# Scan angles, taps and the rounding of one weight piece in another order, in a hybrid S5 and attention layer on eight cores

**Trace summary.** One profiled execution on the slowest core, in us unless ns is written; L12 is line 12 of the kernel. 1 busy time (PEld: TensorE's weight loads), 2 busy tenths in 40 slices (PEclk: granted clock), 3 DMA queues, 4 the chain that ended last, 5 costly groups with the idle time before them and its releaser, 6 DMA issues. The chain is left out here.

```text
span 489.0 us, 5937 instructions; the slowest of 8 cores (476.5 to 489.0 us)
## 1 busy us (share of the span) xinstructions
PE 429.0 (88%) x2111; PEld 298.7 (61%) x2112; DVE 354.2 (72%) x565; ACT 240.9 (49%) x421; POOL 148.9 (30%) x158
## 2 busy tenths in 40 slices
PE   2999999997999999889594999899898899199994
PEld 1778677776888878668442475565486694044441
DVE  3727999798357788867837579897687949959552
ACT  5457854677465534311235533635425649657221
POOL 0005108122334242477699900081000113300000
PEclk9999999997999999999976999999998859589998
DMA  8896655467476312040292136053132334500061
GB/s 223 259 337 220 210 189 198 130 219 242 143 273 242 129 44 86 0 173 1 86 89 87 13 59 199 1 89 96 64 87 43 66 108 145 220 0 0 2 187 72
DMA packets 29605, 61.54 MB, mean 126 GB/s; under 512 B 14744, under 2 KB 16568, under 8 KB 28152
## 3 DMA queue, kind: packets, MB, share of 16 engines
q1 hardware_dynamic: 29576, 61.16, 41.8%
HBM read 55.12 MB, written 4.59 MB: 122 GB/s over the span
## 5 line engine op out<-in xcount | busy, mean ns | idle before, releaser
L878 PE MATMUL past_acc<-past_w_hi,past_x_hi 128*128 128x512 f32 x256 | 106.2, 415 | 11.5 <-DVE past_w_lo L735 9.4
L878 PE MATMUL past_acc<-past_w_hi,past_x_lo 128*128 128x512 f32 x256 | 101.4, 396 | 0.0
L878 PE MATMUL past_acc<-past_w_lo,past_x_hi 128*128 128x512 f32 x256 | 101.2, 395 | 0.0
L1232 PE MATMUL own_acc<-all_weights 128*128 128x512 f16 x312 | 74.8, 400 | 5.3 <-PEq L265 5.3
L539 DVE TENSOR_TENSOR past_x_lo<-all_weights,past_x_hi 128x1024 fp32r<-128x1024 f32 x32 | 41.3, 1292 | 45.0 <-ACT past_x_hi L412 44.8
L878 PEld LDWEIGHTS past_acc<-past_w_hi,past_x_hi 128*128 128x128 f32 x256 | 49.3, 192 | 22.6 <-DVE past_x_lo L539 11.7
L412 ACT CAST past_x_hi<-all_weights 128x1024 fp32r<-128x1024 f32 x32 | 33.4, 1044 | 54.6 <-PE past_acc L878 32.4
L1232 PEld LDWEIGHTS own_acc<-all_weights 128*128 128x128 f16 x312 | 31.8, 104 | 44.4 <-issue 13.2
L878 PEld LDWEIGHTS past_acc<-past_w_hi,past_x_lo 128*128 128x128 f32 x256 | 48.9, 191 | 10.8
L878 PEld LDWEIGHTS past_acc<-past_w_lo,past_x_hi 128*128 128x128 f32 x256 | 49.2, 192 | 9.6
L245 ACT ACTIVATE all_weights<-all_weights,all_gain_scaled 128x256 f16<-128x256 f32 x56 | 25.9, 502 | 48.0 <-DVE all_top L233 27.0
(11 more groups left out here) (309 smaller groups left out, 757.6 us busy)
## 6 DMA issues: line engine op xcount, KB each, us to landing
all_weights<-in_x_t SPq DMA_DIRECT2D x32, 512.0 KB, 5.9
all_weights<-in_x_tok SPq DMA_DIRECT2D x32, 512.0 KB, 4.9
all_weights<-in_w SPq DMA_DIRECT2D x7, 1024.0 KB, 6.6
all_weights<-in_w_out SPq DMA_DIRECT2D x1, 2560.0 KB, 11.2
past_u<-in_w SPq DMA_DIRECT2D x4, 512.0 KB, 7.8
own_cos<-in_x_tok SPq DMA_DIRECT2D x4, 512.0 KB, 8.8
out<-own_sin SPq DMA_DIRECT2D x8, 256.0 KB, 2.0
all_weights<-in_w_out SPq DMA_DIRECT2D x1, 1536.0 KB, 7.0
```

The lines of the kernel that those rows point to most:

```text
L878: last = nc.tensor.matmul(acc[:, t % 3, :], x[:, t % 3, k, :], w[:, k, :], start=m == 0, stop=m == len(steps) - 1)
L1232: last = nc.tensor.matmul(out, w[:, k, c0:c0 + P], x[:, k, :], start=m == 0, stop=m == last_step)
```

**Timings so far.**

| | before |
| --- | --- |
| device time, median of 3 runs | 495.02 us (492.06 to 496.23) |
| profiled execution, its own time | 490.81 us |
| its span on the slowest core (core 2) | 489.0 us |
| spans of the other cores | 476.5 to 484.4 us |
| busy TensorE | 429.0 us, 88% |
| busy VectorE | 354.2 us, 72% |
| busy ScalarE | 240.9 us, 49% |
| busy GpSimd | 148.9 us, 30% |
| granted TensorE clock, mean on core 2 | 0.934 |

**Reference program.**

```python
z = rmsnorm(x, norm_g) @ w_in                      # x: (1, 4096, 1024)
u, g_ssm, q, k, v, g_attn = split(z)
s_t = A * s_(t-1) + B u_t                          # S5: 32 groups of 16 channels, 64 complex states each,
y = Re(C s) + D * u                                #     A = exp(dt * (lam_re + i lam_im)), associative scan
y = gelu(y); y = y * sigmoid(y @ glu_w + glu_b)
o = attention(q, k, v)                             # window of two chunks of 64, sinks, T5 bias, 8 heads, 2 kv heads
h = x + concat(y * silu(g_ssm), o * silu(g_attn)) @ w_out
out = rmsnorm(h, final_norm_g)
```

**Patch.** On VectorE, the first rounding of the angles goes in front of `move_taps`, and `prepare(6)` (scale and low half of piece 6) goes behind the second rounding and the difference. On ScalarE, the copies of projection 9 and of drive 0 go in front of `piece_hi` of piece 6, and the square and the two sines go in front of all of these. TensorE, GpSimd and the DMA queue are as before.

```diff
@@ block.scalar
                     nc.scalar.copy(w_in[:, 4 * n:4 * n + 4, :].rearrange("p g c -> p (g c)"), y_ps[:, n % 2, :]).then_inc(in_moved, 1)
-                self.piece_hi(act, 6)
-                move(9)
-                move_drive(0)
-                move(10)
-                move_drive(1)
 
                 act.wait_ge(angle, 1)
                 nc.scalar.activation(cos[:, :, :], sin[:, :, :], ACT.Sin, scale=math.pi).then_inc(half_sin, 1)
                 act.wait_ge(half_sin, 1)
                 nc.scalar.activation(cos[:, :, :], cos[:, :, :], ACT.Square)
                 nc.scalar.activation(sin[:, :, :], sin[:, :, :], ACT.Sin, scale=6.2831845).then_inc(trig, 1)
+                move(9)
+                move_drive(0)
+                self.piece_hi(act, 6)
+                move(10)
+                move_drive(1)
                 move(11)
                 move_drive(2)
@@ block.vector
                 prepare(5)
+                whole_turns(0)
                 move_taps()
-                whole_turns(0)
                 first_state()
-                prepare(6)
                 whole_turns(1)
                 nc.vector.tensor_tensor(sin[:, :, :], sin[:, :, :], cos[:, :, :], SUB).then_inc(angle, 1)
+                prepare(6)
                 v.wait_ge(trig, 1)
```

**Forecast.** VectorE and ScalarE were taken to set the pace, with TensorE waiting for piece 6 at projection 11. A delay of 2.9 to 4.2 us, taken as 4.0, on 495.0 gave 499.0 us, range 494.5 to 503.0.

**Effect.** Slower: a run takes 1.3% more time than it did.

The changed kernel took 498.77 us (median of 4 runs, 498.01 to 499.64) against 493.54 us before (490.56 to 496.23, 4 runs): a ratio of 1.0127 with a 95% interval of 1.0073 to 1.0181. The medians lie 5.2 us apart. The median before is of four runs, one more than the 495.02 us above. Ratios in this document are of the fast runs alone, without those in which one die is granted a lower clock, while the medians are of all runs, so a ratio need not be the quotient of two medians.

The account below looks back on a forecast made before the run.

Parts of the forecast that it names:

- Projection 11: On TensorE, waiting for piece 6: starts at 343 to 344.3 instead of 337.82; work up to the turns ends 2.9 to 4.2 us later.
- The stall of the taps: On VectorE, the taps' diagonal and sum fall beside GpSimd's earlier operations: taps near 324.9 us instead of 317.8.
- the sum: Forecast time: 495.0 us before plus a 4.0 us shift from the later projection 11, giving 499.0 us.
- The clock at projection 11: On TensorE, turns may run faster without idle time before them, projection 11 slower after one; roughly cancelling, no sizes given.
- No slack behind it: VectorE and TensorE chain behind the turns: no slack seen, so the 4.0 us shift goes to the end.
- the later stretches of low clock: On TensorE, later in the kernel: no term in the 4.0 us; shorter only in the faster case of 492.5 us.
- The other side: Faster case: stalls vanish, copies never bind, later low-clock stretches shorten, earlier scan carries through; near 492.5 us, no separate chance.

**Why the prediction was right.**

**Main cause.** Projection 11 on TensorE needs piece 6 of the weights, and the change put the rounding of piece 6 behind the sines on ScalarE. The low half of piece 6 was whole 35.0 us after that of piece 5 instead of 26.8; TensorE stood idle for 3.46 us and began projection 11 at 35.1 instead of 28.3; the first scanned quarter was summed at 50.4 instead of 45.0 (positions in this part are in us from the mark, the end of the low half of piece 5, on a core with a typical clock where no other is named). With piece 6 rounded in its old place and the copies of projection 9 and of drive 0 back in front of the sines, the early rounding of the angles kept, the time was that of the kernel before: 492.62 against 492.00 us. The two were put back together; that it is piece 6 for which TensorE waits is read from the trace.

**The stall of the taps.** The prediction said that the product and the sum of the taps, two operations with SBUF inputs, would wait behind GpSimd, so that the taps would be whole at 15.4 instead of 8.3 and the Toeplitz copies at about 29.5. The taps came at 15.6, the copies at 29.7. The product alone took 5.07 us instead of 0.67. Without these two operations (and so without the term D u) the changed order took 489.02 us, ratio 0.9965 to the kernel before: with the angles rounded early, the stall is what turned a small gain into the loss. But it costs only where something that TensorE needs stands behind it: with piece 6 in front, the same stall of 5.13 us cost nothing. And it is not the only way to the loss: with the angles rounded late again and the taps whole at 8.3, but piece 6 still behind the sines, the time was 501.12 us.

**Projection 11.** The prediction had it start at 33.5 to 34.8; it started at 35.0 on the slowest core and 35.1 on the typical one. For its 4.0 us the sum had taken about 34.6.

**The clock at projection 11: the term that was mis-sized.** The prediction said that faster turns (the products that turn the scanned state back) and a slower projection 11 would roughly cancel. From the start of the turns to the first sum it took 1.1 us instead of 2.1; projection 11 rose from 5.34 to 7.46 us (7.73 on the slowest core). So 2.1 us were lost against 1.0 gained. With 15 extra products in the idle time projection 11 took 5.35 us, the first sum came 2.1 us sooner, and the kernel stood at 1.0055 instead of 1.0127 (intervals that overlap). The shift at the first sum was thus 5.4 us, not 4.0: about 1.1 us of the difference is clock, the rest the later start of projection 11.

**No slack behind it.** The shift of 5.4 us at the first sum was 4.9 at the last on a typical core (82.4 and 77.5). There that step held.

**What the sum did not have.** The prediction put the later stretches of low clock at nothing. Behind the last sum the changed kernel ran about 13 us at half clock (1.2 GHz, a granted clock of 0.50) on all eight cores (52.5 us up to the output projection instead of 47.4 on a typical core); before, only three cores did. Typical cores so lost 10 us in the profiled executions (134.9 and 124.9). The measured time is that of the slowest core, and the slowest core of the kernel before already had this half clock. That of the changed kernel, core 5, had one more fall, between the first and the last sum (stretch, length, busy us and instructions of PE, PEld, DVE, ACT and POOL, granted clock, DMA share, GB/s):

```profile
368.49:378.49 10.00, 8.24 (x40) 6.02 (x40) 6.69 (x16) 1.49 (x3) 0.00 (x0) 0.68 0.31 55
378.49:388.49 10.00, 10.00 (x46) 8.54 (x46) 9.19 (x17) 5.94 (x9) 0.00 (x0) 0.50 0.15 20
```

The granted clock is 0.68 and 0.50 in these 20 us, 60 to 80 us from the mark, and the last sum is at 88.6 instead of the 82.4 of typical cores. The slowest cores of the two profiled executions stand 8.1 us apart at the output projection (139.5 and 131.4), the medians of the times 5.2 us. Six products in front of the third block of scores took the half clock behind it away: 495.36 us for the change, 489.35 us for the kernel before, still 6.0 us apart.

**How much of the hit was luck.** The order and its waits were foreseen; that 499.0 us lay within 0.3 us of the measured 498.77 is partly luck. The forecast started from 495.02 us and added 4.0; the four runs before have a median of 493.54, and the medians moved by 5.2. The starting value was 1.5 us too high and the added term 1.2 us too low. As a share, the forecast was 0.8% slower and the measured ratio 1.27%: the outcome lies in the class that had been given a chance of 0.35 (slower by over 1%), not in the one thought likeliest, within 1% (0.57).

**The other side.** The named way to 492.5 us had three conditions: the stalls vanish, the copies never bind, and the later stretches of low clock get shorter. The run without the two stalled operations took 489.02 us, 3.0 us below its partner in the medians, ratio 0.9965. There the copies did not bind, one stall of 3.41 us remained, and the later half clock did not get shorter. So this way to a gain existed; in the changed kernel none of the three was met.

**What to carry to other kernels.**

When an operation is moved up so that another engine can start sooner, list what else that engine now runs beside: here an operation of VectorE with two SBUF inputs waited for a running GpSimd operation to its end, however small it was (0.67 us became 5.07), and everything that hangs on it moves too. And when a list of an in-order engine is reordered in favour of one consumer, ask which piece another engine needs first: here TensorE needed the weights before it could use the tables, so the weights belong in front. A 1.5 us idle time of TensorE in front of a long dense stretch can be worth a few spare products (on the kernel before, six of them made it faster by 0.7%).

**What the runs showed of the hardware that was not expected.**

- Granted clock: after an idle time of 3.46 us a block of 24 products of 128x512 took 7.46 to 7.73 us instead of 5.34; with the idle time filled with products, 5.35.
- After a wait of only 1.47 us TensorE fell to half clock for about 13 us (0.56 over 15 us) while it was busy 14.6 of 15 us; with 1.3 us of spare products in that wait the same stretch ran at 1.00, and the kernel before became faster by 0.7% (ratio 0.9931, 0.9887 to 0.9975). Whether a core falls, and for how long (10 to 17 us), differs from core to core of one execution: three of eight before, eight of eight after.
- VectorE's copies out of PSUM were not slowed by GpSimd's operations (0.68 us each), while a product over 16 partitions waited for the whole of one.
